# A gated linear attention recurrence over eight chunks, as one prefix scan per direction and head pair

**Trace summary.** How to read it: one execution, slowest core, us unless ns; L and a number is a source line. 1 busy time by engine, 2 the same in 40 slices (tenths; PEclk the granted TensorE clock), 3 DMA queues, 4 the chain that set the end, 5 groups by cost and what they waited for, 6 DMA issues and landing times.

```text
span 2382.7 us, 57585 instructions
## 1 busy us (share of the span) xinstructions
PE 2198.1 (92%) x26586; PEld 1537.7 (65%) x26586; DVE 483.7 (20%) x1177; ACT 373.1 (16%) x835; POOL 164.1 (7%) x238
## 2 busy tenths in 40 slices
PE   6999779878999999999997895989999999999997
PEld 3654449664444444446554684779988899988885
DVE  1020916642100000002016367220001000000000
ACT  3001543311200000002014332120000000000000
POOL 0010037001000000000010540000000000000000
PEclk9998879857999999999888796789999999999999
DMA  9314140411122222222243300239999999999995
GB/s 320 88 51 137 52 142 4 115 29 44 62 77 73 79 79 71 80 72 78 67 164 111 76 4 1 71 116 350 368 354 366 337 355 372 352 353 348 355 369 221
DMA packets 216213, 402.97 MB, mean 169 GB/s; under 512 B 12193, under 2 KB 82849, under 8 KB 215841
## 3 DMA queue, kind: packets, MB, share of 16 engines
q1 hardware_dynamic: 215968, 399.23, 48.3%
HBM read 398.13 MB, written 1.05 MB: 168 GB/s over the span
## 4 chain that ended last, share of the span: by engine, by line
PE 85%; DVE 6%; ACT 3%; DMA 2%; issue 2%; POOL 2%; SPq 0%; DVEq 0%; POOLq 0%; ACTq 0%
PE ps L1131 18%; PE ps L994 13%; PE ps L1187 10%; PE ps L613 7%; PE ps L1013 6%; PE ps L609 4%; PE ps L968 4%; PE ps L548 2%; PE ps L1137 2%; PE ps L793 2%; PE ps L811 2%; DMA ring<-in_w_mod 1%; PE ps L926 1%; PE ps L1159 1%; PE ps L938 1%
## 5 line engine op out<-in xcount | busy, mean ns | idle before, releaser
L1131 PE MATMUL ps<-ring,arena 128*32 128x256 f32 x7936 | 444.9, 379 | 1.1 <-ACT arena L1522 0.7
L1131 PEld LDWEIGHTS ps<-ring,arena 128*32 128x32 f32 x7936 | 366.4, 110 | 60.7 <-issue 4.0
L994 PE MATMUL ps<-aT,ring 128*128 128x512 f32 x704 | 302.7, 593 | 3.4 <-ACT aT L1296 3.4
L994 PEld LDWEIGHTS ps<-aT,ring 128*128 128x128 f32 x704 | 133.4, 190 | 172.6 <-issue 170.6
L1187 PE MATMUL ps<-ring,arena 128*32 128x256 f32 x4224 | 233.0, 379 | 0.0
L1187 PEld LDWEIGHTS ps<-ring,arena 128*32 128x32 f32 x4224 | 200.2, 110 | 26.5
L613 PE MATMUL ps<-aT,ring 128*128 128x512 f32 (+1 forms) x448 | 166.1, 532 | 0.0
L1972 DVE SCALAR_TENSOR_TENSOR hT<-ps,mcol,hT 128x256 f32<-128x256 f32 x104 | 43.6, 477 | 540.1 <-PE ps L1102 315.8
L1013 PE MATMUL ps<-arena,ring 128*128 128x512 f32 x352 | 151.3, 592 | 1.6 <-DVE arena L1991 1.6
L613 PEld LDWEIGHTS ps<-aT,ring 128*128 128x128 f32 x448 | 85.0, 190 | 79.3 <-issue 75.8
L1013 PEld LDWEIGHTS ps<-arena,ring 128*128 128x128 f32 x352 | 66.8, 190 | 86.1 <-issue 83.7
(11 more groups left out here) (246 smaller groups left out, 2193.5 us busy)
## 6 DMA issues: line engine op xcount, KB each, us to landing
ring<-in_moe_gu SPq DMA_DIRECT2D x352, 512.0 KB, 6.3
ring<-in_moe_down SPq DMA_DIRECT2D x176, 512.0 KB, 6.3
ring<-in_w_mod SPq DMA_DIRECT2D x96, 512.0 KB, 6.6
ring<-in_w_in SPq DMA_DIRECT2D x44, 512.0 KB, 3.6
ring<-in_ffn_gu SPq DMA_DIRECT2D x44, 512.0 KB, 3.5
ring<-in_ffn_down SPq DMA_DIRECT2D x22, 512.0 KB, 3.4
ring<-in_w_out SPq DMA_DIRECT2D x8, 512.0 KB, 10.7
ring<-in_w_out SPq DMA_DIRECT2D x16, 256.0 KB, 10.4
```

The source lines that it names most:

```text
L994: mm = pe.matmul(ps[banks[2 * u + x]][:, :], w[:, k4, P * x:P * x + P], aT[:, k, :], start=(k == 0), stop=(k == KD - 1))
L1131: mm = pe.matmul(out, x, ring[:, s[0]:s[0] + 2, c0:c0 + P], start=first, stop=(k == KD - 1), skip_group_check=True)
```

**Starting point.**

- time, median of 3 runs: 2375.51 us (2373.17 to 2380.32)
- profiled execution, its own time: 2384.5 us
- profiled execution, span: 2382.7 us
- TensorE matmul busy: 2198.1 us (92%), 26586 instructions
- VectorE busy: 483.7 us (20%)
- ScalarE busy: 373.1 us (16%)
- GpSimd busy: 164.1 us (7%)
- chain that ended last, by engine: PE 85%, DVE 6%, ACT 3%, DMA 2%, issue 2%, POOL 2%

**Computes.**

```python
def gla_chunk_scan(q, k, v, log_a, s0):
    tri = jnp.tril(jnp.ones((CHUNK, CHUNK), bool))
    def step(S, inp):
        qc, kc, vc, gc = inp
        b = jnp.cumsum(gc, axis=2)
        diff = b[:, :, :, None, :] - b[:, :, None, :, :]
        decay = jnp.exp(jnp.where(tri[:, :, None], diff, -jnp.inf))
        scores = jnp.einsum('bhtd,bhsd,bhtsd->bhts', qc, kc, decay)
        o = jnp.einsum('bhtd,bhde->bhte', qc * jnp.exp(b), S) + jnp.einsum('bhts,bhse->bhte', scores, vc)
        b_end = b[:, :, -1:, :]
        S = jnp.exp(b_end[:, :, 0, :, None]) * S + jnp.einsum('bhsd,bhse->bhde', kc * jnp.exp(b_end - b), vc)
        return S, o
    S, o = lax.scan(step, s0, tuple(_chunks(t) for t in (q, k, v, log_a)))
    return _unchunk(o), S
```

**Patch.** The per-chunk updates are all computed first, into two banks per direction, and copied into `R_` as (value, chunk) rows. The recurrence over chunks is then one `tensor_tensor_scan` per direction and head pair: row by row, the decays `mx` (zero at each row's first chunk) multiply the running state and the update is added. `Sg` is the state ahead of each chunk, decayed. Scores, updates and outputs are 64x64 tiles, `qz` is gone, and the outputs of both directions are summed in four banks, two from the scores and two from the states; VectorE adds the two kinds. The decays' exponentials are written by ScalarE in full width. The arena's places move with it.

```diff
@@ -325,11 +325,14 @@
...
         kp = ar(GA + 2048, 2, 2, TOK)
-        qz = ar(GA + 4096, 2, 2, 2, TOK)
-        kt = ar(GA + 8192, 2, TILES, 256)
-        pg = ar(GA + 10240, 2, TILES, 4, CHUNK)
-        gw_ = ar(GA + 12288, 2, 4, TOK)
-        ol = ar(GA + 16384, 2, 2, TOK)
+        kt = ar(GA + 4096, 2, TILES, 256)
+        pg = ar(GA + 6144, 2, 2, 2, TILES, CHUNK)
+        gw_ = ar(GA + 8192, 2, 4, TOK)
+        R_ = ar(GA + 12288, 2, 2, HD, CHUNKS)
+        Sg = ar(GA + 14336, 2, CHUNKS, 2, HD)
+        ol = ar(GA + 16384, 2, TOK)
+        mx = ar(GA + 17408, 2, 2, HD, CHUNKS)
+        gmul = small[:, 0:32].rearrange("p (a b c) -> p a b c", a=2, b=2)
 
...
@@ -886,6 +889,8 @@
...
                 early_modulation(layer, "gla")
+                t0 = first_token(layer, "gq")
+                tiles = range(t0 // P, TILES)
                 for d in range(2):
...
@@ -899,51 +904,64 @@
...
                         G.filled(4 + hf, "ktok")
-                        if not tile_needed(layer, 2 * hf):
+                    for p_ in range(2):
+                        pe.wait_ge(*G.emptied(6 + p_))
+                    for pair in range(2):
+                        for tile in tiles:
+                            for c, r in enumerate(half_rows):
+                                t = slice(P * tile + CHUNK * c, P * tile + CHUNK * c + CHUNK)
+                                o = STREAM * pair + CHUNK * tile
+                                for p_, h in enumerate(half_rows):
+                                    mm = pe.matmul(ps[6 + p_][r, o:o + CHUNK], kp[h, d, pair, t], qp[h, d, pair, t],
+                                                   start=True, stop=True)
+                    mm.then_inc(S["gs_psum"], 1)
+                    G.filled([6, 7], "gla_pt", 2)
+                    pe.wait_ge(S["ktok"], G.now("ktok"))
+                    for b in range(2):
+                        pe.wait_ge(*G.emptied(2 * d + b))
+                    for j in range(TILES):
+                        for pair in range(2):
+                            for b in range(2):
+                                g = CHUNK_ORDER[d][2 * j + b]
+                                tile, r = g // 2, half_rows[g % 2]
+                                for p_, h in enumerate(half_rows):
+                                    o = P * pair + HD * p_
+                                    mm = pe.matmul(ps[2 * d + b][h, P * j + HD * pair:P * j + HD * pair + HD],
+                                                   kt[r, d, tile, o:o + HD], gv[r, tile, o:o + HD],
+                                                   start=True, stop=True)
+                    mm.then_inc(S["gw_psum"], 1)
+                    G.filled([2 * d, 2 * d + 1], "gla_s", 2)
+                pe.wait_ge(S["gla_pt"], G.now("gla_pt"))
+                for bank in range(4, 8):
+                    pe.wait_ge(*G.emptied(bank))
+                for d in range(2):
+                    for pair in range(2):
+                        for tile in tiles:
+                            for c, r in enumerate(half_rows):
+                                for p_, h in enumerate(half_rows):
+                                    o = STREAM * pair + CHUNK * tile
+                                    v_ = P * pair + HD * p_
+                                    mm = pe.matmul(ps[6 + c][h, o:o + CHUNK], gv[r, tile, v_:v_ + HD],
+                                                   pg[r, d, p_, pair, tile, :],
+                                                   start=((d, pair, tile) == (0, 0, tiles[0])), stop=(d == 1),
+                                                   skip_group_check=True)
+                first = True
+                for d in range(2):
+                    pe.wait_ge(S["gla_S"], G.next("gla_S", 2))
+                    for k in range(1, CHUNKS):
+                        g = CHUNK_ORDER[d][k]
+                        if not tile_needed(layer, g // 2):
                             continue
-                        pe.wait_ge(*G.emptied(6 + hf))
-                        for tt in range(2):
-                            for c in range(2):
-                                t = slice(P * (2 * hf + tt) + CHUNK * c, P * (2 * hf + tt) + CHUNK * c + CHUNK)
-                                for pair in range(2):
-                                    o = 256 * tt + P * pair
-                                    mm = pe.matmul(ps[6 + hf][CHUNK * c:CHUNK * c + CHUNK, o:o + P],
-                                                   kp[:, d, pair, t], qz[:, d, pair, :, t], start=True, stop=True)
-                        mm.then_inc(S["gs_psum"], 1)
-                        G.filled(6 + hf, "gla_pt")
-                pe.wait_ge(S["ktok"], G.now("ktok"))
-                pe.wait_ge(S["gla_pt"], G.now("gla_pt"))
-                n = 0
-                for k in range(CHUNKS):
-                    for d in range(2):
-                        g = CHUNK_ORDER[d][k]
-                        tile, c = g // 2, g % 2
-                        r = slice(CHUNK * c, CHUNK * c + CHUNK)
                         t = slice(CHUNK * g, CHUNK * g + CHUNK)
-                        bank = n % 4
-                        pe.wait_ge(*G.emptied(bank))
                         for pair in range(2):
-                            mm = pe.matmul(ps[bank][:, P * pair:P * pair + P], kt[r, d, tile, P * pair:P * pair + P],
-                                           gv[r, tile, P * pair:P * pair + P], start=True, stop=True)
-                        mm.then_inc(S["gw_psum"], 1)
-                        G.filled(bank, "gla_s")
-                        if k:
-                            pe.wait_ge(S["gla_s"], G.at("gla_s", G.seen("gla_s") - 2))
-                        n += 1
-                        if not tile_needed(layer, tile):
-                            continue
-                        bank = 4 + (n - 1) % 4
-                        pe.wait_ge(*G.emptied(bank))
-                        for pair in range(2):
-                            pe.matmul(ps[bank][:, HD * pair:HD * pair + HD], state[:, d, pair, :], qp[:, d, pair, t],
-                                      start=True, stop=False, skip_group_check=True)
-                            for p_ in range(2):
-                                h, half = 2 * pair + p_, HD * p_
-                                mm = pe.matmul(ps[bank][half:half + HD, HD * pair:HD * pair + HD],
-                                               gv[r, tile, HD * h:HD * h + HD], pg[r, d, tile, h, :],
-                                               start=False, stop=True, skip_group_check=True)
-                        mm.then_inc(S["go_psum"], 1)
-                        G.filled(bank, "gla_o")
+                            for h in half_rows:
+                                mm = pe.matmul(ps[4 + pair][h, t], Sg[h, d, k, pair, :], qp[h, d, pair, t],
+                                               start=first, stop=(d == 1 or g == CHUNK_ORDER[1][0]),
+                                               skip_group_check=True)
+                        first = False
+                mm.then_inc(S["go_psum"], 1)
+                G.filled([4, 5], "gla_q", 2)
+                G.filled([6, 7], "gla_o", 2)
 
...
@@ -1462,26 +1480,25 @@
...
                 sc.wait_ge(S["gate_f"], G.next("gate_f"))
-                act_(gfac[:, 2:4, :, :, :].rearrange("p a b c d -> p (a b c d)"),
-                           gfac[:, 0:2, :, :, :].rearrange("p a b c d -> p (a b c d)"), ACT.Exp).then_inc(
-                               S["gate_fe"], G.up("gate_fe"))
+                for d in range(2):
+                    for pair in range(2):
+                        m = act_(mx[:, d, pair, :, 1:], rep(gmul[:, d, pair, 1:], 1, HD), ACT.Exp)
+                    m.then_inc(S["gate_fe"], G.up("gate_fe"))
                 for d in range(2):
...
                                           S["ktok"], G.up("ktok"))
-                n = 0
-                for k in range(CHUNKS):
-                    for d in range(2):
-                        t0 = CHUNK * CHUNK_ORDER[d][k]
-                        n += 1
-                        if not tile_needed(layer, t0 // P):
-                            continue
-                        sc.wait_ge(S["go_psum"], G.next("go_psum"))
-                        sc.copy(ol[:, d, :, t0:t0 + CHUNK],
-                                      ps[4 + (n - 1) % 4][:, 0:P].rearrange("p (a b) -> p a b", a=2)).then_inc(
-                                          S["gla_o"], G.up("gla_o"))
+                    sc.wait_ge(S["gw_psum"], G.next("gw_psum"))
+                    w = psum[:, 1024 * d:1024 * d + 1024].rearrange("p (b j a e) -> p a e j b", b=2, j=TILES, a=2)
+                    for pair in range(2):
+                        sc.copy(R_[:, d, pair, :, :].rearrange("p e (j b) -> p e j b", b=2), w[:, pair]).then_inc(
+                            S["gla_s"], G.up("gla_s"))
+                sc.wait_ge(S["go_psum"], G.next("go_psum"))
```

(88 more changed lines are left out.)

**Effect.** The kernel now needs 3.0% less time.

The kernel after takes 2306.29 us (median of 4 runs, 2298.94 to 2312.04) against 2377.91 us before (4 runs, 2373.17 to 2385.10): a ratio of 0.9695, 95% interval 0.9654 to 0.9736, or 71.6 us off. Its profiled execution took 2302.79 us with a span of 2301.0 us.

A forecast was written before the change was run, and what follows sets the result against it. TensorE's matmuls, turn after turn, were taken to bound the two recurrences; savings of 30 (layer 0), 24 (layer 1), 10 (padded queries) and 4 (GpSimd) sum to 68 us off, 2307 us, 8 in 10 between 2290 and 2326.

The forecast's parts named there:

- The main cause: Both layers' recurrences: TensorE sets the pace of 16 successive turns, busy 48.33 of 50 us and 37.35 of 45.
- Recurrence with its scores, layer 0: Layer 0, end of gates to last output: estimated 27 us, where before it was 57; 30 us off.
- The same in layer 1: Layer 1's recurrence, with half the outputs: estimated 20 us where it was about 44; 24 us off.
- The padded queries: Gates of both layers: zero-padded queries' multiplications and memsets go, saving 5 us in each layer.
- GpSimd's sums: GpSimd drops two sums of 1.27 us in layer 0 and two of 0.7 in layer 1, 4 us.
- Sum: Whole kernel: 30 + 24 + 10 + 4 = 68 us off, giving 2307 us.
- the price of a 64x64 tile: TensorE in the new stages: 1.20/32 = 0.037 us near full clock, about 0.065 at a clock of 0.53.
- The 4, 4 and 8 products: A full old turn: 4 updates with 128 columns, 4 state or zero-filled 128-wide products, 8 small ones.
- 248 and 160 tiles: New recurrences: 64x64 tiles without waits between them, 248 in layer 0, 160 in layer 1, scores and updates included.
- the path through the new stage: Layer 0's 27 us: 16 us of tiles, 4 of transposes, plus exponentials, copies, scans and sums not everything hidden.
- layer 1's time before: Layer 1, end of gates to last output in the kernel before: about 44 us.
- The danger named: Small tiles don't overlap, costing about 0.22 us each: 408 make 90 us, time about 2386 us; slower 0.02.

**Why the prediction was right.**

The time was forecast at 2307 us and came out at 2306.3 us. The main cause is the one named: TensorE's own matmuls filled the 16 turns of each recurrence (in layer 0 1.93 us a turn at full clock and 3.20 us at half, with no other engine on the chain), and as 64x64 tiles, made in long runs, they take a fraction of that time. That the total met the forecast to 1 us is luck in part: several of its readings were off, and they cancelled.

The experiments put the parts in order.

- With only the padded queries gone and the scores in small tiles, the kernel took 2370.2 us against 2378.1.
- With the score outputs made ahead of the turns, the states' products in 64x64 tiles and both directions summed in the banks, but turn by turn and with the updates still 128 wide, it took 2330.1 us. No run separates the parts of this step. By the chains, a turn at half clock fell from 3.20 us to 1.77: the state outputs from 1.24 to 0.62 as 64x64 tiles, and the score outputs' 0.82 out of the turn. The score outputs were 64x64 tiles before too. They gained by being made in one run: all of layer 0's took 2.35 us at full clock, where each of 16 turns had spent 0.82 us at half clock (0.52 at full).
- With the updates in 64x64 tiles too, it took 2310.8 us. In layer 1, where both kernels' last turns ran at half clock, this gave 8.0 us, so the small tiles pay without a faster clock.
- The hoisted updates and the prefix scan on top of that are the whole change, 2306.3 us, a last difference that the runs can't tell from none (the stages show 3.2 and 4.0 us).

Term by term, forecast and measured:

- Recurrence with its scores, layer 0: 30 us off forecast (57 to 27), 35.0 measured (57.2 to 22.2).
- The same in layer 1: 24 forecast (44 to 20), 21.1 measured (40.2 to 19.1).
- The padded queries: 5 us in each layer forecast, 5.2 and 5.9 measured; the reason given, that VectorE sets the pace of layer 1's gates and only the second direction counts in layer 0, held.
- GpSimd's sums: 4 us forecast in all, 3.5 and 1.8 us measured up to the output projection.
- Sum: 68 forecast, 72.5 by the traces, 71.6 by the medians.

Three readings were wrong.

The first is the price of a 64x64 tile, where two faults cancelled. It was read as 0.037 us from a row of 32 instructions in 1.20 us. But an f32 matmul is two instructions, so the row held 16 tiles at 0.075 us. (The 4, 4 and 8 products that the forecast counts in a turn are instructions too, while its 248 and 160 tiles are whole matmuls.) On the other hand that row's tiles use two of the array's four 64x64 quadrants (rows to the same columns), where the new scores, updates and score outputs use all four: 128 instructions, 64 tiles, took 2.09 us at full clock, 0.033 us a tile. The outputs from the states kept to two quadrants and cost 0.063 us a tile (111 instructions in 3.48 us).

The second is the path through the new stage. Layer 0's forecast of 27 us put 16 us of tiles and 4 us of transposes one after the other (with the other terms that it prices they come to 27.9 us, before the copies). The tiles came to 11.9 us of busy time, as the clock, assumed at 0.53, was 0.97 in the last 14.4 us of the stage. Of these and the transposes only 7.6 us are on the chain of 22.2 us; the rest ran beside ScalarE and VectorE. Against that, 3.9 us of scans and their products and 1.4 us of masking are on the chain, where the forecast gave the products (0.99 us each on VectorE) and the masking no price.

The third is layer 1's time before. The 44 us came from a stretch that began at 1462, while the gates ended at 1467.1; from there to GpSimd it was 40.2 us. This is why layer 1 gave less than forecast: its new stage, 19.1 us, was shorter than the 20 forecast.

The danger named, that a tile would cost its latency of 0.22 us, did not come: each matmul instruction of the score outputs still lasts 0.218 us in the trace, but they overlap, and 128 of them in a row took 2.09 us.

The waits between turns, which the change does away with, were worth little: made turn by turn again with small tiles, the kernel needs 0.78 us of VectorE's time a turn and its median is 4.5 us higher, within the intervals.

**What to carry to other kernels.**

Before unrolling a recurrence into a scan, look at which engine fills a turn: where TensorE is busy for the whole of it, the cost of its matmuls comes first, and may be enough: here smaller tiles, and the products that wait for no state taken out of the turns. Padding two heads with zeros to fill 128 columns cost time here: a turn's state outputs took 1.24 us at half clock as padded products and 0.62 us as 64x64 tiles. Order the tiles so that consecutive ones fall in different quadrants, which the rows of the next section speak for, though no run changed the order alone. Count what a row counts: for f32 a matmul is two instructions.

**What the runs showed of the hardware.**

Consecutive 64x64 tiles overlapped by quadrant: with all four in turn, 128 instructions took 2.09 us at full clock, 0.0163 us each; with two, 111 took 3.48 us, 0.031 us each. The Trainium skill, "TensorEngine Tiling (Array Packing)", Key Properties, says that tiles work independently and can load weights and multiply in parallel; the traces agree, by this factor of 1.9.

TensorE's clock did not follow its busy share. In the kernel with wide updates it was busy for 16.00 of 16.00 us in layer 0's turns and stood at 0.50 (1.2 GHz); with small updates it was busy for 7.97 of 9.60 us and stood at 1.00 (2.4 GHz). In the kernel with only the padded queries gone, the clock was at full speed (1.00) from the first turn's start, 489.87 us, to 493.3 us, near the end of the second turn, and at 0.50 from there to the end of the turns; TensorE was busy all of this time. What brings it down isn't settled by these runs.

VectorE took longer with a stride: the product that reads scan and decays eight elements apart took 0.99 us for 448 columns, where a plain product over 512 columns took 0.68 us. The Trainium skill, "SBUF — State Buffer", "Door 1: The DMA port swizzle", says that each access which crosses into a new 16-byte line pays a penalty, and that such a line holds four f32 values; the numbers here are in line with it.
